# Expert routing of a one-core layer kernel: order and format of the router's small matrix products

## The edit

The `sum` products move ahead of `r` on PE, and VectorE waits for `r` on its own before the logits. ACT copies the triangle of ones and the matrix of ones into a tile of type fp32r (`counting`), and `sel` becomes fp32r too, so that the `rank` and `count` products are of fp32r operands, one pass instead of two. The `count` products move from behind `rank` to behind the first gather. Between `x` and `rank` PE makes nine products of the identity with 256 columns of a constant, into a PSUM bank whose contents are not used.

```diff
+    KEEP_BUSY = 9
...
-        score, sel, rank = (placed(n, [P, C, NE], "rwx", w) for n, w in (("score", 5416), ("sel", 5512), ("rank", 5608)))
+        score, rank = placed("score", [P, C, NE], "rwx", 5416), placed("rank", [P, C, NE], "rwx", 5608)
+        sel, counting = rounded("sel", [P, C, NE], "rwx", 5512), rounded("counting", [P, 2, P], "work", 8960)
...
-        qr = Steps(ctx, nc, "e_pe0", ["r", "x", "sum", "rank", "count"] + [f"g{g}" for g in range(4)])
-        ar = Steps(ctx, nc, "e_act0", ["y", "root", "z", "scaled", "ex", "e2"] + [f"g{g}" for g in range(4)])
+        qr = Steps(ctx, nc, "e_pe0", ["sum", "r", "x", "rank", "g0", "count", "g1", "g2", "g3"])
+        ar = Steps(ctx, nc, "e_act0", ["y", "counting", "root", "z", "scaled", "ex", "e2"] + [f"g{g}" for g in range(4)])
...
             j = KD - 1
+            pe.wait_ge(squared, 1)
+            ones = K("ones")
+            for c in range(C):
+                mm(ps[:, 3, c:c + 1], acc[:, c * P:(c + 1) * P], ones[:, 0:1], start=True, stop=False)
+                ins = mm(ps[:, 3, c:c + 1], square[:, c * P:(c + 1) * P], ones[:, 0:1], start=False, stop=True)
+            qr.done(ins, "sum")
             pe.wait_ge(ar.sem, ar.at("y"))
...
             qr.done(ins, "x")
-            pe.wait_ge(squared, 1)
-            earlier, ones = K("lt_le", b=P), K("ones")
-            for c in range(C):
-                mm(ps[:, 3, c:c + 1], acc[:, c * P:(c + 1) * P], ones[:, 0:1], start=True, stop=False)
-                ins = mm(ps[:, 3, c:c + 1], square[:, c * P:(c + 1) * P], ones[:, 0:1], start=False, stop=True)
-            qr.done(ins, "sum")
+            for n in range(KEEP_BUSY):
+                mm(ps[:, 2, 0:256], ident, K("lt_le"), start=True, stop=True)
+            pe.wait_ge(ar.sem, ar.at("counting"))
             pe.wait_ge(vr.sem, vr.at("sel"))
             for c in range(C):
                 for e in range(c + 1):
-                    left = (earlier if e == c else ones)[0:ROWS[e], :]
+                    left = counting[0:ROWS[e], 0 if e == c else 1, :]
                     ins = mm(ps[:, 0, c * NE:(c + 1) * NE], left, sel[0:ROWS[e], e, :], start=(e == 0), stop=(e == c))
             qr.done(ins, "rank")
-            for e in range(C):
-                ins = mm(ps[:, 4, 0:NE], ones[0:ROWS[e], :], sel[0:ROWS[e], e, :], start=(e == 0), stop=(e == C - 1))
-            qr.done(ins, "count")
...
                 qr.done(gather(0), "g0")
+                for e in range(C):
+                    ins = mm(ps[:, 4, 0:NE], counting[0:ROWS[e], 1, :], sel[0:ROWS[e], e, :], start=(e == 0), stop=(e == C - 1))
+                qr.done(ins, "count")
                 pe.wait_ge(vr.sem, vr.at("take"))
...
             ar.done(fn(y[:, j % AHEAD_ROWS, :], res[:, j, :], ACT.Copy, scale=par("g_moe", j)), "y")
+            fn(counting[:, 0, :], K("lt_le", b=P), ACT.Copy)
+            ar.done(fn(counting[:, 1, :], K("ones"), ACT.Copy), "counting")
             act.wait_ge(vr.sem, vr.at("var"))
...
             then(nc.vector.reciprocal(rstd[:, :], rstd[:, :]), "inv")
+            dve.wait_ge(qr.sem, qr.at("r"))
```

## The computation

```python
def rmsnorm(x, g):
    xf = x.astype(jnp.float32)
    y = xf * lax.rsqrt(jnp.mean(xf * xf, axis=-1, keepdims=True) + RMS_EPS)
    return (y * g.astype(jnp.float32)).astype(x.dtype)
...
def hmoe(xn, w_r1, b_r1, w_r2, b_r2, w_g, w_u, w_d):
    ...
    lg = (t @ w_r1).astype(f32) + b_r1.astype(f32)
    grp = jnp.argmax(lg, axis=-1)
    p_grp = jnp.take_along_axis(jax.nn.softmax(lg, axis=-1), grp[:, None], axis=-1)
    le = ((t @ w_r2).astype(f32) + b_r2.astype(f32)).reshape(-1, MOE_GROUPS, MOE_PER_GROUP)
    le = jnp.take_along_axis(le, grp[:, None, None], axis=1)[:, 0]
    top_v, top_i = lax.top_k(le, MOE_TOPK)
    gate = jax.nn.softmax(top_v, axis=-1) * p_grp
    eid = grp[:, None] * MOE_PER_GROUP + top_i
    comb = jnp.sum(jax.nn.one_hot(eid, MOE_EXPERTS, dtype=f32) * gate[..., None], axis=1)
    h = jax.nn.silu(jnp.einsum('td,edf->tef', t, w_g)) * jnp.einsum('td,edf->tef', t, w_u)
    h = h * comb.astype(h.dtype)[..., None]
    return jnp.einsum('tef,efd->td', h, w_d).reshape(B, L, D)
```

## Where the time went without the edit

| | |
|---|---|
| time before, median of 3 runs | 2062.42 us (2062.3 to 2066.18) |
| profiled execution, own time | 2067.27 us |
| its span | 2065.3 us |
| PE busy over the span | 1861.7 us (90%) |
| DVE busy | 945.5 us (46%) |
| ACT busy | 600.9 us (29%) |
| mean granted PE clock | 0.951 of full speed |
| DMA over the span | 409.32 MB, mean 198 GB/s |
| the DMA rate in most slices from 1600 us on | 430 to 432 GB/s |

### Profiler output for the unedited kernel

One profiled execution on the slowest core, in us unless ns is written; L12 is line 12 of the kernel. 1 busy time (PEld: TensorE's weight loads), 2 busy tenths in 40 slices (PEclk: granted clock), 3 DMA queues, 4 the chain that ended last, 5 costly groups with the idle time before them and its releaser, 6 DMA issues. The chain is left out here.

```text
span 2065.3 us, 33673 instructions
## 1 busy us (share of the span) xinstructions
PE 1861.7 (90%) x13379; PEld 1556.3 (75%) x13379; DVE 945.5 (46%) x1522; ACT 600.9 (29%) x842; POOL 361.5 (18%) x331
## 2 busy tenths in 40 slices
PE   7999999998999999999999899999988877877776
PEld 7999999997787777877777799999977544443332
DVE  6553445556465464654656444555544122112113
ACT  5333232323223132231332433334444111000112
POOL 0630012212120321203212000184023000000002
PEclk9999999999999999999999999999998989888887
DMA  7444354433222132221311434643672999999995
GB/s 276 164 152 177 117 173 152 166 129 110 82 81 98 46 108 69 81 103 41 113 63 51 161 151 183 250 163 130 234 316 123 410 430 431 431 432 431 431 430 238
DMA packets 46599, 409.32 MB, mean 198 GB/s; under 512 B 6580, under 2 KB 8376, under 8 KB 16696
## 3 DMA queue, kind: packets, MB, share of 16 engines
q1 hardware_dynamic: 46520, 408.17, 51.0%
HBM read 396.98 MB, written 11.18 MB: 198 GB/s over the span
## 5 line engine op out<-in xcount | busy, mean ns | idle before, releaser
L380 PE MATMUL ps<-x_high,w_high 128*128 128x288 f32 x928 | 256.1, 302 | 9.6 <-ACT w_high L586 9.2
L381 PE MATMUL ps<-x_rest,w_high 128*128 128x288 f32 x928 | 251.8, 298 | 0.0
L380 PEld LDWEIGHTS ps<-x_high,w_high 128*128 128x128 f32 x928 | 176.0, 190 | 13.0 <-ACT w_high L586 10.4
L381 PEld LDWEIGHTS ps<-x_rest,w_high 128*128 128x128 f32 x928 | 176.1, 190 | 0.5
L542 ACT ACTIVATE w_high<-w_raw 128x2048 fp32r<-128x2048 f32 x57 | 109.2, 1915 | 152.9 <-DMA w_raw<-in_w_main 78.5
L1108 PE MATMUL ps<-x_high,r_high 128*128 128x288 f32 x512 | 145.2, 309 | 0.0
L653 DVE TENSOR_TENSOR w_rest<-w_raw,w_high 128x2048 fp32r<-128x2048 f32 x58 | 137.4, 2371 | 13.1 <-ACT w_high L542 12.7
L385 PE MATMUL ps<-x_high,w_rest 128*128 128x288 f32 x928 | 132.1, 295 | 1.0 <-DVE w_rest L653 1.0
L1108 PE MATMUL ps<-rx_low,r_high 128*128 128x288 f32 x480 | 130.7, 298 | 0.0
L1594 POOL TENSOR_TENSOR xm<-ring,const 128x512 f32<-128x512 f32 x56 | 73.0, 1303 | 320.0 <-DVE ring L1491 226.6
L385 PEld LDWEIGHTS ps<-x_high,w_rest 128*128 128x128 f32 x928 | 126.0, 188 | 1.2 <-DVE w_rest L653 1.2
(11 more groups left out here) (574 smaller groups left out, 4252.6 us busy)
## 6 DMA issues: line engine op xcount, KB each, us to landing
w_raw<-in_w_main SPq DMA_DIRECT2D x57, 1024.0 KB, 4.9
ring<-in_w_g SPq DMA_DIRECT2D x32, 1024.0 KB, 4.9
half_b<-in_w_egu SPq DMA_DIRECT2D x16, 2048.0 KB, 22.4
half_a<-in_w_egu SPq DMA_DIRECT2D x15, 2048.0 KB, 18.2
ring<-in_w_u SPq DMA_DIRECT2D x32, 512.0 KB, 3.5
ring<-in_w_gate SPq DMA_DIRECT2D x8, 2048.0 KB, 7.9
ring<-in_w_out SPq DMA_DIRECT2D x8, 2048.0 KB, 8.1
half_d<-in_w_egu SPq DMA_DIRECT2D x8, 2048.0 KB, 22.5
```

The lines of the kernel that those rows point to most:

```text
L380: mm(o, high[:, t % 2, k, :], x_h[:, k, :], start=(k == 0), stop=False)
L381: ins = mm(o, high[:, t % 2, k, :], x_l[:, k, :], start=False, stop=False)
```

## Expected

The expert stage was taken as bound by its weight loads. Norm sums 0.8, rank passes 1.4, count -0.2 and clock 1.8 summed to 3.8 us, from 2062.4 to 2058.6 us, range 2056.6 to 2061.6.

## Measured

The edit hardly moved the run time (-0.32%).

| | before | after |
|---|---|---|
| time, median of the timed executions | 2062.42 us (2057.49 to 2066.18) | 2056.16 us (2053.03 to 2061.69) |
| ratio of the times | | 0.9968, 95% interval 0.9959 to 0.9977 |
| span of the profiled execution | 2065.3 us | 2054.1 us |
| PE busy over the span | 1861.7 us | 1847.5 us |
| mean granted PE clock | 0.951 | 0.962 |

The kernel is faster by 0.32%, 6.3 us by the medians. The forecast was 2058.6 us with a range of 2056.6 to 2061.6 us.

The account below looks back on a forecast made before the run.

Parts of the forecast that it names:

- bound by its weight loads: Expert stage: from 1600 us on the DMA moves about 430 GB/s almost to the end, after some 7 us idle.
- The norm sums ahead of the router products: Router: sums begin 1.0 us earlier; two more copies ahead of ScalarE's table load and the wait for `r` leave about 0.8.
- Fewer passes and the clock for rank: Rank: six passes instead of 12 save 1.4 us; a held clock saves another 0.7, of which some two thirds is counted.
- The nine unused products: PE before rank: 18 passes of 256 columns, about 4 us at full clock, ending before `sel`, to hold the clock.
- The way to slower: Clock falls anyway, products take 7.7 us, rank slips past 1587, gather runs at half: about 2063.3 us; slower given 0.05.
- The first gather of tokens at full clock: First gather, 4.86 us before against 2.92 later: a held clock saves 1.9 us, of which some two thirds is counted.
- Comes off the end one for one: Stage's end: whatever brings the load at 1600.27 us forward shortens the kernel by the same amount.
- best case: Router sum with all of the clock's gain: 4.6 us, against 2.0 without the clock.

## Review

### Why the forecast fell short: the router's sum came out, the last turn was not in it

**The main cause.** The changed kernel took 2056.16 us instead of 2062.42. Its expert stage is 6.6 to 7.1 us shorter in the traces (481.8 and 481.9 us against 488.6 and 488.9), in two places. The router stretch, from the first weight load issued inside the stage to the load that the first expert products release (below: the released load), fell from 23.55, 24.35 and 24.36 us in three traces with the old router to 19.95, 20.08 and 19.95 us in three with the new one, 4.1 us on average. The last turn of experts, at the other end of the stage, takes 3 us less, because less of it falls into the low clock. The forecast had the first (3.8 us) and not the second.

**What bounds the stage.** The forecast took the stage as bound by its weight loads, and that was right up to the last of them. The DMA stands idle at the end of the router, and the load that ends the pause sets the time of the later ones: in eight traces of six kernels the last first-layer weights let PE start 418.4 to 419.2 us behind that load.

**The norm sums ahead of the router products**, put at 0.8 us, came out differently from trace to trace. In the first two traces `sel`, the matrix of the chosen experts, came 0.1 us later after the change. In the other traces with the old order it came 11.2 us behind the stage's first load, against 9.9 to 10.1 with the whole change, 1.1 to 1.3 us earlier. The reason is where the clock falls. In the first trace of before, the sums ran at full clock (a row of two passes 0.28 to 0.36 us). In the second, as in the changed kernel, the clock fell among them (0.57 us a row). With the whole change but the nine unused products, the sums ran at full clock in the new order too, and `sel` came at 9.29 us instead of 9.86, 0.6 us earlier. One trace was too little to size this term.

**Fewer passes and the clock for rank** (each token's place among its expert's tokens), put at 1.4 us and two thirds of 0.7, came out: from `sel` to the gather 4.45 us became 2.5. With nothing but the nine unused products added to the kernel before it was 3.12 us, and with the whole change but these products 3.12 us as well.

**The nine unused products** were to hold the clock, take about 4 us and end before `sel`. They did something else. In the traces of the changed kernel the clock had already fallen among the norm sums when they began. They took 5.8 to 6.0 us and lasted until rank began, and the clock came back 3.5 to 4.0 us into them: in the first trace it is 0.50 from 1574.16 to 1580.16 us, 0.85 on average over the next 1.00 us, and 1.00 behind that. So they brought the clock back instead of holding it, and they filled the 2 us before rank that the forecast had left idle. The way to slower that it named did not come: rank began 0.15 us behind `sel`, against 0.06 before. Its 7.7 us for the products at half clock was too low by its own pace: 18 passes of 0.24 us are 4.3 us, and twice that is 8.6.

**The first gather of tokens at full clock**, counted at two thirds of 1.9 us, came in full between the first two traces: 2.94 us instead of 4.86. Over all traces the part from the gather's start to the released load fell from 8.7 to 9.2 us to 7.46. But it hangs on both parts of the change. With the nine products alone the clock fell again about 1 us into the gather, which took 4.57 us; with all but them it took 4.67 us. Alone, the products shortened the router stretch to 23.27 us only. So the step that credited the products by themselves with the gather's clock was too simple. That the sum, 3.8 us, came near the 3.6 and 4.3 us of the two pairs of traces is in part luck: the sums' term came out between 0.1 us lost and 1.3 us won, and the gather's in full.

**"Comes off the end one for one" is the step that failed.** It took the tail, from the released load to the end, as fixed. That took 465.0 and 464.6 us before and 462.0 and 461.7 us after. The last loads arrive at the DMA's pace, and behind them PE is the bound: it has waited over 3 us for the last first-layer weights and starts on them at the low clock. How long that lasts makes 6.4 us or 5.1 us for these products, and 5.3 or 3.9 us for the first down products. With the old router and eight unused products around the last first-layer products, both pieces ran at full clock and the tail took 462.0 us instead of 464.6 to 465.0, with the last first-layer weights at most 0.4 us earlier. With the same eight products in the changed kernel it took 461.6 us. So most of the tail's gain is the clock there, and not earlier weights. The changed kernel had no more to win from the clock there: in all five traces with a short tail the second group of down products starts 428.3 to 428.8 us behind the released load, and with the eight products PE waits 1.63 us for its weights.

The Trainium skill, page "TensorE: Matmul & The Clock Gate", section "HAM oscillation — how this bites in real kernels", tells of a matmul kernel in which the DMA wait for the next slice of an operand throttles TensorE again, so that the next group of products starts cold. The traces agree in part: behind waits of 3.49 and 3.15 us a row of the last group took 1.07 us, against 0.60 to 0.62 at full clock; but with five unused products ahead of a wait of 3.22 us the group started at full clock, so the length of the wait alone does not decide it here.

**What stays open.** All three traces of kernels with the nine products and no others have the short tail (461.7 to 462.0 us), and the three with neither the nine nor the eight have the long one (464.6 to 465.0 us). A router that ends earlier may, 450 us later, move the last turn against the clock's low stretches, but that the nine products always do so is not shown. The kernel before with the nine products alone has a stage of 485.1 us in its trace, 3.6 us less than before, while its timed executions were only 0.07% faster (interval 0.17% faster to 0.03% slower). So its tail is likely not short in all of them. The eight products in the last turn of the kernel before cut 2.6 to 3.0 us from its tail in the trace, while its timed executions were 0.10% faster, about 2 us, with an interval that just includes no change. The second measurement of the changed kernel, 2058.40 us, 4.1 us faster than before (ratio 0.9969 to 0.9990), is also below its traces' 6.9 us, and it lies inside the forecast's range of 2056.6 to 2061.6 us. So part of the 6.3 us of the first measurement may be luck of this kind. With the eight products in the last turn of both kernels, so that their tails agree, the timed executions are 5.2 us apart, which is then the router's share and chance. The range of the forecast ended at 2056.6 us because it had no term but the router, whose best case was 4.6 us.

### What to carry to other kernels

When a change moves the point from which transfers run without a pause, read the far end of that stretch too: the work behind the last transfer is exposed, and here TensorE, after waits of 3.15 to 4.68 us in six traces, started on it at the low clock. Unused products can bring the clock back and still lose it to what follows: here they gave the gather its full clock only together with the changes to the small products ahead of it, 2.94 us against 4.57 without these. And where the executions of one kernel spread over 9 us, compare the stage's own time, counted from an event inside it, over several traces, before a gain of 4 us is put down to anything.

### What the runs showed of the hardware

- The code ahead of the expert stage is the same in all these kernels, and the stage's first load behind it was still issued anywhere between 1567.4 and 1576.8 us. Where the low clock falls differs from one execution to the next. The kernel before had its router's fall about 4.7 us behind the stage's first load in one trace and about 1.5 us in another, and from the first load to `sel` the same work took 9.86 or 11.20 us.
- A clock that had risen during the nine products fell again some 5 us behind them: in the kernel before with these products alone, PE was granted 1.00, then 0.79 and 0.50 in the 2 us stretches around the gather's start, although PE was busy for 1.77 and 1.69 us of the first two. What ran between the products and the gather were 18 passes of 32 columns, with waits of 0.83 and 0.54 us.
- A wait of 3.22 us left the clock full in one trace (the next row took 0.62 us) and a wait of 3.15 us did not in another (1.07 us). In the first, five unused products had run at full clock ahead of the wait; in the second, first-layer products, most rows of which took 1.06 to 1.09 us.
